# Projecting the queries ahead of the keys, with the foreign tokens' input work spread wider

### What is the reference?

```python
h = rms_norm(x, norm_pre_w[l], NORM_EPS)
proj = h @ w_in[l]                                   # (B, S, 11264)
q, k, v, z_a, u_glu, z_c, ga, gc = jnp.split(proj, split_points, axis=-1)
q = partial_rotary(q.reshape(B, S, 8, 2, 64), positions)   # first 16 of 64 dims
k = partial_rotary(k.reshape(B, S, 8, 2, 64), positions)
o = diff_attention(q, k, v, lam)      # causal, softmax 1 - lam * softmax 2, times v
o = rms_norm(o, subln_w[l], SUBLN_EPS) * (1.0 - lam_init)
y_attn = (o.reshape(B, S, 1024) * silu(z_a)) @ w_o_attn[l]
u = u_glu + b_glu[l]
u = u[..., :1024] * sigmoid(u[..., 1024:])           # GLU
u = causal_depthwise_conv(u, w_dw[l], b_dw[l])       # width 31
u = layer_norm(u, ln_g[l], ln_b[l], LN_EPS)
y_conv = (silu(u) * silu(z_c)) @ w_pw2[l] + b_pw2[l]
m = sigmoid(ga) * y_attn + sigmoid(gc) * y_conv
x = x + rms_norm(m @ w_out[l], norm_post_w[l], NORM_EPS)
```

### What does the change do?

- The panels of the queries come ahead of those of the keys in the weights' order (`panel_cols`, `P_Q0`, `P_Q`, `P_K0`, `P_K`), and the loop runs all queries first: the rotated query panel, 3 plain ones, then the rotated key panel and 3 plain ones. `LAST`, which held panels 12 and 13 together, no longer does.
- `oth_run` stands behind two of three GLU units, three of four z units, and the query units until all pieces are done.
- `oth_sums` and `oth_factors` follow the queries, and `oth_spread` follows the first key group, that of the core's own tokens.
- The buffers of the projections (`csb` and on) begin behind the sums `So` and `Sx` (`So_end`), which now live on during the queries, and their handover is split in two.
- The table of cosines and sines is loaded and scaled for the own groups once for the queries and once for the keys.
- The LayerNorm epilogues stand behind every fourth query unit once no foreign pieces are left, and behind every second key unit.

```diff
--- before.py
+++ after.py
@@ -207,17 +207,17 @@
         return [c + 64 * hc + 8 * jj + d for jj in (2 * j, 2 * j + 1) for hc in range(16) for d in range(8)]
     p = [rng(C_GLU + 128 * c, 128) + rng(C_GLU + 1024 + 128 * c, 128) for c in range(8)]
     p += [rng(C_ZA + 256 * g) for g in range(4)]
-    p += [dims(C_K, 0), dims(C_Q, 0)] + [dims(C_K, j) for j in range(1, 4)] + [dims(C_Q, j) for j in range(1, 4)]
+    p += [dims(C_Q, j) for j in range(4)] + [dims(C_K, j) for j in range(4)]
     p += [rng(C_V), rng(C_V + 256), rng(C_ZC), rng(C_V + 512), rng(C_V + 768), rng(C_ZC + 256), rng(C_ZC + 512), rng(C_ZC + 768)]
     for k in range(8):
         p += [rng(C_GA + 256 * k), rng(C_GC + 256 * k)]
     return p
 
 
-P_GLU, P_ZA, P_K0, P_Q0, P_K, P_Q, P_F = 0, 8, 12, 13, 14, 17, 28
+P_GLU, P_ZA, P_Q0, P_Q, P_K0, P_K, P_F = 0, 8, 12, 13, 16, 17, 28
 P_V = (20, 21, 23, 24)
 P_ZC = (22, 25, 26, 27)
-LAST = {0: 2, 1: 2, 2: 3, 12: 15, 13: 15}
+LAST = {0: 2, 1: 2, 2: 3}
 ND = 144
 
 
@@ -417,7 +417,7 @@
     w4v = cw[:, 0:256].rearrange("p (c k) -> p c k", c=8)
     lamv = cw[:, 256:512]
 
-    m = Bump(r1)
+    m = Bump(r1, So_end)
     csb = m.f32(2 * FM)
     crs = m.f32(2 * FM)
     rp = [m.f32(2 * FM) for k in range(2)]
@@ -1131,7 +1131,7 @@
         if n % 3 == 2:
             next_conv()
         glu_ev(cc, g)
-        if NX:
+        if NX and n % 3 < 2:
             oth_run()
     t.op('dve', lambda e: e.tensor_scalar(out=sublnw, in0=sublnw, scalar1=1.0 - LAM_INIT, scalar2=None, op0=ALU.mult),
          reads=['cf'], writes=['sublnw'])
@@ -1146,44 +1146,59 @@
         if n in (3, 8, 13):
             next_conv()
         za_unit(g, u, zb)
+        if NX and n % 4 < 3:
+            oth_run()
+    phase0 = [('So', k) for k in range(3)] + [('Sx', k) for k in range(8)] + [('xso', k) for k in range(4)] + [('dgx', k) for k in range(9)]
+    phase1 = [('u4', i) for i in range(4)] + [('wdg', 0), ('wdg', 1)] \
+        + ['ysq', ('ta', 0), ('ta', 1), ('tg', 0), ('tg', 1), ('zat', 0), ('zat', 1), ('dg', 0), ('dg', 1), ('dg', 2)]
+    lnbuf = all_s1 + all_s2 + [('yT', cc, g) for cc in range(8) for g in range(NG)]
+    kqbuf = ['csb', 'crs', ('rp', 0), ('rp', 1)] + [('kst', k) for k in range(4)]
+    t.handover(phase1, kqbuf)
+    cs_load(0)
+    stats()
+    kb = Banks(list(range(8)))
+    epi = [0]
+
+    def next_epi():
+        if epi[0] < 8:
+            ln_epi(epi[0])
+            epi[0] += 1
+    for g in range(NG):
+        cs_scale(g)
+        cs_load(g + 1 if g + 1 < NG else 0)
+        kq_rope(P_Q0, True, g, kb)
+        if g == 0:
+            stats_end()
+    qp = [(jp, ci, g) for jp in range(1, 4) for ci in range(2) for g in range(NG)]
+    for n, (jp, ci, g) in enumerate(qp):
+        kq_plain(P_Q + jp - 1, True, jp, ci, g, kb)
         if NX and nx[0] <= NP:
             oth_run()
-            if n == 3:
-                oth_run()
-    assert nx[0] == (NP + 1 if NX else 0)
-    phase1 = [('So', k) for k in range(3)] + [('Sx', k) for k in range(8)] + [('xso', k) for k in range(4)] + [('u4', i) for i in range(4)] + [('wdg', 0), ('wdg', 1)] \
-        + [('dgx', k) for k in range(9)] + ['ysq', ('ta', 0), ('ta', 1), ('tg', 0), ('tg', 1), ('zat', 0), ('zat', 1), ('dg', 0), ('dg', 1), ('dg', 2)]
-    lnbuf = all_s1 + all_s2 + [('yT', cc, g) for cc in range(8) for g in range(NG)]
-    kqbuf = ['csb', 'crs', ('rp', 0), ('rp', 1)] + [('kst', k) for k in range(4)]
+        elif n % 4 == 3:
+            next_epi()
     if NX:
+        assert nx[0] == NP + 1
         oth_sums()
         t.handover([('So', k) for k in range(3)] + [('Sx', k) for k in range(8)], [('dgx', k) for k in range(9)])
         t.handover([('xso', k) for k in range(4)], [('Rx', k) for k in range(3)])
         oth_factors()
-        oth_spread()
-    t.handover(phase1, kqbuf)
-    cs_load(0)
-    stats()
-    kb = Banks(list(range(8)))
     for g in range(len(KG)):
         cs_scale(g)
         if g + 1 < len(KG):
             cs_load(g + 1)
         kq_rope(P_K0, False, g, kb)
-        if g == 0:
-            stats_end()
-        if g < NG:
-            kq_rope(P_Q0, True, g, kb)
-    plain = [(False, jp, ci, g) for jp in range(1, 4) for ci in range(2) for g in range(len(KG))] \
-        + [(True, jp, ci, g) for jp in range(1, 4) for ci in range(2) for g in range(NG)]
-    for n, (isq, jp, ci, g) in enumerate(plain):
-        kq_plain((P_Q if isq else P_K) + jp - 1, isq, jp, ci, g, kb)
-        if n % 4 == 1 and n // 4 < 8:
-            ln_epi(n // 4)
+        if NX and g == 0:
+            oth_spread()
+    kp = [(jp, ci, g) for jp in range(1, 4) for ci in range(2) for g in range(len(KG))]
+    for n, (jp, ci, g) in enumerate(kp):
+        kq_plain(P_K + jp - 1, False, jp, ci, g, kb)
+        if n % 2 == 1:
+            next_epi()
+    assert epi[0] == 8
     attbuf = [('KT', 0), ('KT', 1), ('QT', 0), ('QT', 1), ('Vone', 0), ('Vone', 1)] + [('VA', k, u) for k in range(2) for u in range(NK)] \
         + [('ET', k) for k in range(3)] + [('osb', p, i) for p in range(2) for i in range(NT)] + [('accs', k) for k in range(4)] \
         + ['t0s', ('zt', 0), ('zt', 1), 'zs']
-    t.handover(phase1 + lnbuf + kqbuf + [('Rx', k) for k in range(3)], attbuf)
+    t.handover(phase0 + phase1 + lnbuf + kqbuf + [('Rx', k) for k in range(3)], attbuf)
     load_head(0)
     load_head(1)
     lam_setup()
```

### Where does the old version spend its time?

How to read it: one execution, slowest core, us unless ns; L and a number is a source line. 1 busy time by engine, 2 the same in 40 slices (tenths; PEclk the granted TensorE clock), 3 DMA queues, 4 the chain that set the end, 5 groups by cost and what they waited for, 6 DMA issues and landing times.

```text
span 1186.5 us, 21787 instructions; the slowest of 8 cores (1177.3 to 1186.5 us)
## 1 busy us (share of the span) xinstructions
PE 1100.3 (93%) x8042; PEld 675.6 (57%) x8042; DVE 548.2 (46%) x1287; ACT 323.9 (27%) x500; POOL 102.0 (9%) x196
## 2 busy tenths in 40 slices
PE   2699999999999998899878899999999999999995
PEld 1356556886666774577444466666666666654442
DVE  5564444426644236766777533333333333315333
ACT  3442223432011165466444311111111111102111
POOL 1111010010201100000000001101101010000000
PEclk9799999999999998899899899999999999999998
DMA  8928758553755622322142315236275283164442
GB/s 250 222 41 163 154 104 158 104 87 73 133 111 109 138 57 57 56 43 52 40 72 37 48 24 108 42 66 105 46 135 98 45 143 49 23 178 160 155 162 94
DMA packets 49359, 116.93 MB, mean 99 GB/s; under 512 B 5472, under 2 KB 11872, under 8 KB 45920
## 3 DMA queue, kind: packets, MB, share of 16 engines
q0 software_dynamic: 27648, 62.93, 32.6%
q1 hardware_dynamic: 21312, 52.35, 14.2%
q10 hardware_dynamic: 288, 0.18, 0.0%
HBM read 161.76 MB, written 16.58 MB: 150 GB/s over the span
## 4 chain that ended last, share of the span: by engine, by line
PE 82%; DVE 8%; issue 3%; ACT 3%; DMA 1%; DVEq 0%; SPq 0%; ACTq 0%
PE ps L1276 21%; PE ps L649 11%; PE ps L816 11%; PE ps L1328 10%; PE ps L770 10%; PE ps L1286 5%; PE ps L1280 5%; PE ps L693 3%; PE ps L922 2%; PE ps L1021 2%; PE ps L899 2%; DVE r L958 1%; DVE r L1028 1%; DVE zoz L970 1%; DMA r<-usc 1%
## 5 line engine op out<-in xcount | busy, mean ns | idle before, releaser
L1276 PE MATMUL ps<-hTo,wring 128*128 128x384 bf16 x1536 | 257.7, 326 | 0.0
L1276 PEld LDWEIGHTS ps<-hTo,wring 128*128 128x128 bf16 x1536 | 150.4, 98 | 99.5 <-issue 0.5
L164 POOL DMA_DIRECT2D wring<-wp x176 | 93.3, 548 | 842.3 <-PE ps L1276 243.4
L649 PE MATMUL ps<-hTo,wring 128*128 128x384 bf16 x768 | 135.2, 339 | 10.1 <-ACT hTo L545 4.2
L770 PE MATMUL ps<-wring,hTo 128*128 128x256 bf16 x1152 | 136.3, 273 | 1.3 <-PE ps L899 1.2
L1293 ACT ACTIVATE zoz<-zoz 128x384 f32<-128x384 f32 x96 | 50.1, 523 | 316.7 <-DVE zoz L1291 316.7
L816 PE MATMUL ps<-hTo,wring 128*128 128x384 bf16 x768 | 125.0, 326 | 0.0
L770 PEld LDWEIGHTS ps<-wring,hTo 128*128 128x128 bf16 x1152 | 108.8, 98 | 21.6 <-issue 8.5
L649 PEld LDWEIGHTS ps<-hTo,wring 128*128 128x128 bf16 x768 | 77.0, 102 | 66.3 <-issue 21.2
L1291 DVE TENSOR_TENSOR zoz<-ps,R 128x384 f32<-128x384 f32 x96 | 53.5, 558 | 128.6 <-PE ps L1276 128.6
L905 ACT ACTIVATE r<-ps 128x1024 bf16<-128x1024 f32 (+2 forms) x104 | 92.8, 905 | 47.2 <-PE ps L899 43.7
(11 more groups left out here) (114 smaller groups left out, 1014.6 us busy)
## 6 DMA issues: line engine op xcount, KB each, us to landing
wring<-wp POOLq DMA_DIRECT2D x176, 256.0 KB, 7.0
r<-usc SPq DMA_DIRECT2D x32, 295.2 KB, 8.6
hTo<-xr SPq DMA_DIRECT2D x9, 1024.0 KB, 6.1
out<-hTo SPq DMA_DIRECT2D x18, 512.0 KB, 3.3
r<-xf SPq DMA_DIRECT2D x11, 768.0 KB, 8.4
r<-wop POOLq DMA_DIRECT2D x4, 1024.0 KB, 13.7
zoz<-wop POOLq DMA_DIRECT2D x4, 1024.0 KB, 15.4
r<-wout POOLq DMA_DIRECT2D x4, 1024.0 KB, 20.8
```

Of the source, the lines that this page charges most:

```text
L164: eng.dma_start(out=it[1][0], in_=it[1][1]).then_inc(self.dsem[it[2]], 16)
L649: t.op('pe', lambda e, dc=dc, x=x: e.matmul(bank(2 * par + x, n), lhsT=w[:, dc, 128 * x:128 * x + 128], rhs=hTo[:, dc, c:c + n], start=(dc ...
L1276: t.op('pe', lambda e, dc=dc, k=k, w=w, o=o, cs=cs, c0=c0, n=n: e.matmul(o[k], lhsT=w[:, dc, cs], rhs=hTo[:, dc, HALO + c0:HALO + c0 + n], ...
```

### How fast was the old version?

| what | value |
|---|---|
| time, median of 3 runs | 1184.86 us (1184.51 to 1188.22) |
| time of the profiled execution | 1188.11 us |
| span of the slowest core (core 0) | 1186.5 us |
| spans of the even cores 0, 2, 4, 6 | 1186.5, 1177.6, 1179.4, 1177.8 us |
| spans of the odd cores 1, 3, 5, 7 | 1179.0, 1177.3, 1178.7, 1178.4 us |
| granted clock, cores 0 and 1, mean | 0.974 and 0.979 |
| TensorE busy on core 0 | 1100.3 us (93%) |
| VectorE busy on core 0 | 548.2 us (46%) |
| ScalarE busy on core 0 | 323.9 us (27%) |

### Did it help?

The kernel needs nearly the same time, 0.25% less.

The changed kernel takes 1183.77 us (median of 19 runs, 1180.03 at the least), the kernel before 1186.09 us (19 runs): a ratio of 0.9975 with a 95% interval of 0.9965 to 0.9985, so 0.25% or about 3 us faster.

The account below looks back on a forecast made before the run. The slowest core bounds the time: core 0 at 1186.5 us, its own change about zero, the odd cores' 12 to 18 us off the end. With chance in core 0's lag (about 1180 us without it), 1184 us, range 1179 to 1189.

Parts of the forecast that it names:

- a change within 0.3%: Whole kernel: the time stays within 0.3% of the kernel before, chance 0.63; faster by more 0.25, slower by more 0.12.
- the even cores hold the end: Whole kernel: even cores, at 1177.6 to 1186.5 us, set the time even if odd cores fall to about 1163 us.
- the change is worth zero on the even cores: Query and key projections on core 0: reordered matmuls, three more table loads and scalings, none on its path; sum about zero.
- three more scalings: Table scalings added on core 0's VectorE, busy only 83.19 of 180 us there; claimed to cost nothing on the path.
- The gain of the odd cores, 12 to 18 us: Odd cores, about 100 to 440 us: thinner foreign input work removes two waits, 17.5 us at most, and some low-clock time.
- 11.2 us for the convolution input: Core 1: TensorE's wait for the shifted convolution input, sharing a queue with the foreign loads; 11.2 us, should mostly go.
- 6.3 us for the root of the foreign sums: Core 1: TensorE's wait for the root of the foreign sums; 6.3 us, should mostly go with factors behind the query units.
- The lag of core 0: Core 0 ends 8 us behind its equals, called chance and not tied to the changed stage; without it about 1180 us.
- The way to the slower side: Start of attention, even cores: keys stored last delay the first head's loads, TensorE idles and drops its clock; about 1192 us.

### Why was the prediction right, and where its reasons were not?

**The main cause.** The kernel was predicted at 1184 us and took 1183.77 us. The time is that of the slowest of eight cores, and two separate effects had to meet. The odd cores, whose foreign input work was thinned, ended 8 to 11 us earlier (1180.1 to 1171.2 us in the median with the change on them alone). That alone changed nothing: 1188.46 us, a ratio of 1.0012 with an interval of 0.9997 to 1.0028, because the even cores end at 1182 us. The even cores, in turn, ended 3.6 us earlier (1182.0 to 1178.4 us with the change on them alone), because the change shifts VectorE's program by 12 instructions and not because of its new order; that alone changed nothing either (0.9996, 0.9981 to 1.0011), since the odd ones then hold the time at 1179.7 us and above. Together they gave 0.9975 (0.9965 to 0.9985), about 3 us, which is what the even cores give and no more.

**The number: in part luck.** The 1184 us stood less than 1 us below the first three runs of the kernel before (median 1184.86 us), so it forecast almost no change. Over 19 runs that kernel takes 1186.09 us, and the change is worth 3 us. The forecast of a change within 0.3% came true, but the interval reaches to 0.35%.

**That the even cores hold the end: right.** The prediction said that with no foreign tokens they would keep the time whatever the odd cores won. In the changed kernel an even core was the slowest in all 19 runs. With a quarter of the contraction of the z units left out on the even cores, the same change was worth 8.5 us (1184.59 against 1176.05 us) and not 3. So the expected gain did exist; it lay off the path that sets the end.

**That the change is worth zero on the even cores: wrong, by 3 to 4 us.** The step that failed was to put three more scalings on a half idle VectorE, in the projections of queries and keys, at zero because they are on nobody's path. Their work indeed is not: TensorE stayed busy for 178.14 of 180 us there (178.29 before). But they and 9 semaphore waits more shift the rest of VectorE's program by 12 instructions, and VectorE stalls by about 350 ns at fixed places that lie 128 instructions apart. In the attention, where TensorE waits for VectorE to free its banks, it matters under which operations these places fall. With the old order of queries and keys kept on the even cores and 12 memsets added that write what nobody reads, their spans fell from 1182.3 to 1179.2 us (1182.0 in the kernel before on the same chip), and the time with the changed odd cores fell to 0.9968 (0.9954 to 0.9983) of the kernel before. With 116 memsets more in the changed kernel, 128 places with the 12, the spans returned to 1182.1 us and the time to 0.9998 (0.9983 to 1.0012). The projecting of the queries first, the second load of the table and the later epilogues are thus not what made the even cores faster.

The Trainium skill, page "Runtime: NRT & Kernel Launch", section "Instruction fetch mechanics", says that instructions are refilled in blocks of 256 and that the cost of crossing a block is mostly hidden. The measured distance here is 128 records, and the stall shows in full where the record ahead of the place is a semaphore wait (a gap of 396 to 407 ns in place of 44 to 55). Whether it is the refill, no run here shows.

**How 350 ns become 3.6 us: partly open.** Four stalls are exposed in the attention of the old program and three in the new, so their sum alone gives too little. A single one does reach TensorE: its wait for VectorE's last scaling of the attention is 0.9 us on all twelve profiled even cores where VectorE's instructions lie on the old places (four each of the kernel before, of the one with the change on the odd cores alone and of the one with 116 memsets), and 0.5 us on all twelve where they lie 12 places further (the changed kernel, the change on the even cores alone, the 12 memsets).

A larger part is TensorE's granted clock. In the attention it falls to half (1.2 in place of 2.4 GHz) for some microseconds at a time, at times that differ from core to core and run to run, and the last such stretch can lie in the gated projections, the last stage, which begins at about 660 us and in which TensorE waits for nothing after the first 15 us. There it costs its full price. From the first matmul of that stage to the end 516.6 to 517.3 us pass on the twelve cores where the clock stays full, 518.4 to 519.5 us on the ten with a stretch of 3.4 us at half, and 520.0 and 520.2 us on the two with 6.8 us; the first two groups lie 1.7 us apart in the mean, half of 3.4 us. With the old places nine of twelve even cores had such a stretch there, with the places moved by 12 three of twelve. Of the 1.9 us by which the second twelve end earlier in the mean, this stage gives 1.3 us and the attention 1.0 us; the stages ahead take 0.4 us back. In the attention itself a low stretch can cost less, since a wait can absorb it; one such case stands in the last section.

Why the moved places keep the clock full there is only argued. TensorE's wait for VectorE to empty the PSUM banks of the z pieces was 12.1 to 13.1 us on the even cores before and 8.8 to 12.4 us after the change, but 11.5 to 12.4 us with the 12 memsets, which gain as much. The mean clock of the even cores over the runs that the ratios use is much the same, 0.9805 before, 0.9806 with the change on them alone and 0.9807 with the 12 memsets, as if the low stretches moved and did not become fewer; but it is 0.9788 where the odd cores alone are changed and the even ones run the old program. So it is shown that the places of the stalls make the difference; the way from there to the full 3.6 us is shown only in part.

**The gain of the odd cores, 12 to 18 us: too high.** They gained 8 to 11 us. The sum took all of two waits, 11.2 us for the convolution input and 6.3 us for the root of the foreign sums. The second went entirely. The first was read from core 1 alone, where it fell to 5.6 us; over the four odd cores it was 7.9 us before and 5.4 us after. A reason would be that the shifted input still shares its queue with the foreign loads, thinned as they are; no run tests it. And a wait that the sum had at nothing arose: 3.3 us for ScalarE's last work on the z units, ahead of the LayerNorm statistics. These three rows make 6.3 + 2.5 - 3.3 = 5.5 us where the prediction had 17.5; the rest of the 8 to 11 us came with the clock and smaller waits and was not priced row by row. The clock did come back with the work, from 0.83 to 0.97 on core 1 between 200 and 260 us. The Trainium skill, page "TensorE: Matmul & The Clock Gate", section "What's actually happening", says that low is the default state and activity releases it; by these two numbers the trace agrees.

**The lag of core 0: chance, but not of core 0.** In the profiled execution core 0 took 1186.5 us and its equals 1177.6 to 1179.4 us. The prediction called this lag chance and held that without it the time would be about 1180 us. But over 24 runs of the kernel before, the medians of cores 0, 2, 4 and 6 are 1182.3, 1182.0, 1182.5 and 1181.6 us. Any even core can have a bad run, and the worst of the four is at 1184.2 us in the median of the same runs. One profiled execution showed three good draws and one bad, and 1180 us would have needed four good ones.

**The way to the slower side** was that the keys, stored last, would delay the first head's loads. They did not in the profiled execution: on core 0 TensorE is busy 49.24 us between 440 and 500 us, against 49.74 before, at a clock of 0.89 in both.

### What carries over to other kernels?

Where cores run different programs, price a change per kind of core and take the maximum. Shorten the other kind in an experiment to see what the change is really worth, and put it on one kind at a time before you explain a small gain. A difference of some tenths of a per cent can come from where instructions lie and not from what they do; padding the unchanged program by the same number of instructions is a cheap control, and padding the changed one by the rest of the distance is the other half of it. Do not read a core's lag from one profiled execution.

### What did the hardware show?

- VectorE stalls by about 350 ns at places 128 records apart, counted with its semaphore waits. It shows in full where the record ahead of the place is a semaphore wait: 396 to 407 ns pass from the end of that wait in place of 44 to 55 (core 2, 400 to 750 us). Elsewhere less of it shows: in the kernel with 12 memsets 141 ns at place 1339, and nothing at place 1595. Moving an unchanged VectorE program by 12 places changed the median span of the even cores by 3 us in 1180.
- A low stretch of TensorE's clock costs its full price where TensorE waits for nothing: 3.4 us at half the clock lengthened the gated projections by 1.7 us in the mean (516.6 to 517.3 us without on twelve even cores, 518.4 to 519.5 us with it on ten). In the attention it can cost almost nothing: on core 2 of the kernel with the change on the even cores alone, the clock was at half for 6.8 us from 643 us on, and a wait of 2.6 us for VectorE, which core 2 has before 651.2 us in the kernel before, vanished. From the matmul at 643.6 us to the same later one 14.34 us passed, and 14.13 us in the kernel before, at full clock.
- With a quarter of the z units' contraction left out, some 16 us of matmuls, the even cores ended only 10 us earlier in the kernel before and 7.5 us earlier in the changed one.
